# Issuing a block's row gather one step later, behind the previous block's store, on GpSimd's queue

## The chip, the cores and the metric

The kernel runs on one core of a Trainium2 chip. The metric is the device time of one execution in microseconds (us); lower is better. Five engines work beside each other, each with its own queue of instructions: TensorE (PE in the profile, its weight loads PEld), VectorE (DVE), ScalarE (ACT), GpSimd (POOL) and SyncE (SP). An engine takes its instructions in order and waits at one whose semaphore has not reached its count.

## The reference

A two-layer encoder trunk over 1024 tokens of width 1024, in float32. Layer 0 mixes tokens with windowed attention, layer 1 with differential attention. After each comes a mixture of experts: four groups of eight experts, the best group and its best two experts for each token.

```python
for i in range(DEPTH):
    hn = rmsnorm(x, norm_mix[i])
    x = x + (windowed_gqa_attention(...) if i % 2 == 0 else differential_attention(...))
    x = x + hierarchical_moe(rmsnorm(x, norm_ffn[i]), ...)
return rmsnorm(x, final_norm)

def expert_block(args):                       # 128 gathered rows, one expert
    xb, e = args
    hid = jax.nn.silu(xb @ w_gate[e]) * (xb @ w_up[e])   # 1024 -> 512
    return hid @ w_down[e]                               # 512 -> 1024
```

The change lies in the mixture alone, which is run twice, once per layer.

## The kernel before

**Blocks.** The routing stage writes the normed tokens to HBM (`hn_rows`), and makes a table that lists for each block of 96 slots (CAP) the tokens of one expert. 32 blocks are in use in each layer with these inputs, so 64 in all. `Experts.run` takes the blocks in turn. Every engine has its own program, and the order of each is written out by hand: `in_turn` (L1534 and on) runs step 0, step 1, a hardware loop over the middle steps and a last step; POOL before the change has a loop of its own.

**The work of step b, by engine.** Every product is done in three passes over high and low parts of both operands (`times`, L1622 to L1624), so ACT makes a high part (cast, L1503) and DVE a low part (subtraction, L1508) of every weight piece of 1 MB, six pieces a block.

- SP loads the weights of the next block piece by piece, each as soon as DVE has made the low part that frees its raw buffer.
- PE: gate product of block b into G; transposes of hid of block b-1 (`turn_h`); up product of b into U; transposes of the gathered rows of block b+1 (`turn_x`, L1635, from `xg` into XT); down product of b-1 into Y.
- ACT: Silu of G; high parts of the gate and the first up piece of b+1; `x_part` of b+1 (L1689, from XT); the second up piece; first down piece of b; `y_part` of b-1 (L1698, Y to `y`); second down piece.
- DVE: the low parts in the same order, with `x_part` of b+1 (L1732) and `gate_times_up` of b (L1743) between them.
- POOL: `gather` copies one column of the table to `pick` (L1586), waits until the transposes of the block before have emptied `xg`, and issues an indirect DMA that fetches 96 rows of 4 KB into `xg` (L1591). `store` waits for `y_part` and issues the DMA of `y` to HBM (L1597).

There is one buffer each of `xg`, `pick` and `y`. So the gather of block n can start once `turn_x` of block n-1 is over, and `turn_x` of block n, on PE ahead of the down product, waits for it to land.

**POOL's order before.** It issues the gathers of blocks 0, 1, 2 and 3, then the store of block 0, and in its loop for b from 2: gather of b+2, then store of b-1. The gather of n stands ahead of the store of n-3. Its last three stores come after the loop.

Of the kernel before, what the change touches and what calls it, by code (L numbers as in the profile page):

```python
# [69 lines left out]
def wait_apart(eng, sem, count, passed):  # L70


    eng.wait_ge(sem, count)
    eng.sem_inc(passed, 1)
# [1396 lines left out]
class Experts:  # L1471
# [39 lines left out]
    def run(self):  # L1511
# [3 lines left out]
        with ExitStack() as ctx:  # L1515
# [5 lines left out]
            pick = sb(f"{name}_pick", [CAP, 1], I32)  # L1521
# [15 lines left out]
            def steady_blocks(eng):  # L1537

                return eng.value_load(self.control[0:1, 0:1], min_val=EXPERTS - 3, max_val=ROWS - 3)

            def in_turn(eng, step):

                last = steady_blocks(eng) + 2
                step(0, True, False)
                step(1, False, False)
                with eng.Fori(2, last) as b:
                    step(b, False, False)
                step(last, False, True)
                return last

            with nc.Block() as block:
                @block.sync
                def _(sp):
                    def load(w, piece, b, expert):
                        sp.wait_ge(lo_done[w], 2 * b + piece - 1)
                        self.load(sp, w, piece, expert)

                    def expert_of(b):
                        return sp.value_load(self.control[0:1, bass.ds(b + 1, 1)], min_val=0, max_val=EXPERTS - 1)

                    last = steady_blocks(sp) + 2
                    for piece in range(2):
                        load(2, piece, 1, 1)
                    second = expert_of(2)
                    for w in range(2):
                        for piece in range(2):
                            load(w, piece, 2, second)
                    with sp.Fori(2, last) as b:
                        following, expert = expert_of(b + 1), expert_of(b)
                        for w in range(2):  # L1570
                            for piece in range(2):
                                load(w, piece, b + 1, following)
                        for piece in range(2):
                            load(2, piece, b, expert)

                    expert = expert_of(last)
                    for piece in range(2):
                        sp.wait_ge(lo_done[0], 2 * last + 1 + piece)
                        self.load(sp, 2, piece, expert, 0)

                @block.gpsimd
                def _(pool):
                    def gather(b):
                        if not (isinstance(b, int) and b == 0):
                            pool.wait_ge(gathered, 16 * b)
                        pool.tensor_copy(pick[:, :], self.table[:, b:b + 1] if isinstance(b, int) else self.table[:, bass.ds(b, 1)])\  # L1586
                            .then_inc(picked, 1)
                        if not (isinstance(b, int) and b == 0):
                            pool.wait_ge(x_turned, b)
                        wait_apart(pool, picked, b + 1, pick_seen)  # L1590
                        pool.indirect_dma_start(out=xg[:, :], out_offset=None, in_=self.hn_rows,  # L1591
                                                in_offset=bass.IndirectOffsetOnAxis(pick[:, :], 0)).then_inc(gathered, 16)

                    def store(b):
                        pool.wait_ge(y_copied, b + 1)
                        rows = self.out_rows.rearrange("(r c) n -> r c n", c=CAP)
                        pool.dma_start(rows[b] if isinstance(b, int) else rows[bass.ds(b, 1)].rearrange("r c n -> (r c) n"),  # L1597
                                       y[:, :]).then_inc(y_stored, 16)

                    last = steady_blocks(pool) + 2  # L1600
                    for b in range(4):
                        gather(b)
                        if b >= 3:
                            store(b - 3)
                    with pool.Fori(2, last - 1) as b:
                        gather(b + 2)
                        store(b - 1)
                    for b in (last - 2, last - 1, last):
                        store(b)

                    pool.wait_ge(y_stored, 16 * (last + 1))

# [213 lines left out]
```

## Time and profile before

| | us |
|---|---|
| median of 3 runs | 2654.52 (2650.67 to 2656.30) |
| the profiled execution, device time | 2650.67 |
| its span in the profile | 2649.0 |
| PE busy | 2327.3 (88%) |
| DVE busy | 1896.5 (72%) |
| ACT busy | 1550.3 (59%) |
| POOL busy | 331.2 (13%) |

Times in the views are from the start of the span. Busy time on POOL counts its own instructions; an indirect DMA's row is the time in which POOL issues it, and not the transfer, which ends later. In a timeline row the numbers are start, duration, engine, line, operation, output<-inputs and count; in brackets stand the engine's idle time before the row and what ended it. A row with x2 merges two instructions that follow each other, or that are issued in one stretch. A pick row whose idle time ended with a DMA of `m_xg` tells when the gather before it had landed, since L1586 waits for that.

### The profile page before, as it was taken

How to read it: one execution, taken by the hardware profiler on the slowest of the kernel's cores; microseconds unless marked ns; L12 is line 12 of the kernel's file. 1: busy time of each engine (PE TensorE's matmuls, PEld its weight loads, DVE VectorE, ACT ScalarE, POOL GpSimd, SP SyncE). 2: the span in 40 equal slices, each digit the busy share in tenths (PEclk: the TensorE clock that was granted, in tenths of full speed). 3: DMA queues.
4: the chain of work that ended last, by engine and by line, in shares of the span. 5: the costliest groups of instructions: out<-in, count | busy, mean ns of one | idle time of the engine just before them, and what ended most of it. 6: DMA issues, size and time to landing. Idle time of an engine off the chain costs nothing. (4 is left out here: it accounts for less than half of the span.)

```text
span 2649.0 us, 34467 instructions
## 1 busy us (share of the span) xinstructions
PE 2327.3 (88%) x11464; PEld 1759.8 (66%) x11464; DVE 1896.5 (72%) x2453; ACT 1550.3 (59%) x2036; POOL 331.2 (13%) x268
## 2 busy tenths in 40 slices
PE   7899989459999999929999999998955999999991
PEld 5666658447777776727787777776843777777771
DVE  6775572668988888858566676556266988898885
ACT  5554450437787777725555555555042787778772
POOL 0000020211222111030000000002021222122102
PEclk9999999779999999969999999999976999999996
DMA  3013020649999999852000000002154999999995
GB/s 120 25 52 98 24 72 32 212 151 390 393 404 397 395 392 401 348 172 88 24 24 24 24 24 24 0 24 72 32 197 149 378 403 396 397 396 402 396 369 210
DMA packets 129503, 538.49 MB, mean 203 GB/s; under 512 B 23233, under 2 KB 52033, under 8 KB 80289
## 3 DMA queue, kind: packets, MB, share of 16 engines
q1 hardware_dynamic: 110496, 470.62, 46.7%
q0 software_dynamic: 18944, 67.12, 7.3%
q8 instruction: 29, 0.48, 0.1%
q14 instruction: 34, 0.27, 0.0%
HBM read 487.50 MB, written 50.20 MB: 203 GB/s over the span
## 5 line engine op out<-in xcount | busy, mean ns | idle before, releaser
L1508 DVE TENSOR_TENSOR m_lo_gate<-m_raw_gate,m_hi_gate 128x2048 fp32r<-128x2048 f32 x128 | 289.1, 2289 | 99.6 <-ACT m_hi_gate L1503 99.5
L1503 ACT CAST m_hi_down<-m_raw_down 128x2048 fp32r<-128x2048 f32 x124 | 236.2, 1906 | 106.6 <-PEq L848 67.1
L1508 DVE TENSOR_TENSOR m_lo_down<-m_raw_down,m_hi_down 128x2048 fp32r<-128x2048 f32 x124 | 279.5, 2283 | 10.6 <-ACT m_hi_down L1503 10.2
L1508 DVE TENSOR_TENSOR m_lo_up<-m_raw_up,m_hi_up 128x2048 fp32r<-128x2048 f32 x124 | 283.1, 2283 | 4.8 <-ACT m_hi_up L1503 4.3
L1503 ACT CAST m_hi_gate<-m_raw_gate 128x2048 fp32r<-128x2048 f32 x132 | 246.7, 1906 | 17.9 <-DMA m_raw_gate<-in_moe_w_gate_dram 17.9
L1503 ACT CAST m_hi_up<-m_raw_up 128x2048 fp32r<-128x2048 f32 x128 | 244.5, 1912 | 18.0 <-DMA m_raw_up<-in_moe_w_up_dram 17.1
L1622 PE MATMUL m_G<-m_hi_gate,m_x_hi 128*96 128x512 f32 x512 | 206.2, 403 | 11.4 <-DVE m_x_lo L1732 11.3
L1591 POOL DMA_INDIRECT m_xg<-hn_rows,m_pick x64 | 154.7, 2417 | 417.9 <-PE m_XT L1635 403.0
L1622 PE MATMUL m_U<-m_hi_up,m_x_hi 128*96 128x512 f32 x512 | 205.2, 401 | 0.0
L1623 PE MATMUL m_G<-m_hi_gate,m_x_lo 128*96 128x512 f32 x512 | 204.9, 400 | 0.0
L1624 PE MATMUL m_G<-m_lo_gate,m_x_hi 128*96 128x512 f32 x512 | 202.9, 396 | 0.0
L1623 PE MATMUL m_U<-m_hi_up,m_x_lo 128*96 128x512 f32 x512 | 201.8, 394 | 0.0
L1624 PE MATMUL m_U<-m_lo_up,m_x_hi 128*96 128x512 f32 x512 | 200.2, 391 | 0.0
L1622 PE MATMUL m_Y<-m_hi_down,m_h_hi 128*96 128x512 f32 x496 | 198.0, 399 | 0.0
L1623 PE MATMUL m_Y<-m_hi_down,m_h_lo 128*96 128x512 f32 x496 | 195.8, 395 | 0.0
L1624 PE MATMUL m_Y<-m_lo_down,m_h_hi 128*96 128x512 f32 x496 | 194.2, 392 | 0.0
L1237 DVE CUSTOM_DVE_ANT_0 a_probs<-a_S,a_bias 128x1024 f32<-128x1024 f32 x128 | 151.6, 1222 | 38.2 <-PE a_S L1348 35.1
L1138 ACT ACTIVATE a_probs<-a_probs,a_neg 128x1024 f32<-128x1024 f32 x128 | 146.2, 1145 | 28.2 <-DVE a_neg L1242 28.2
L1369 PE MATMUL a_TO<-a_v_rows,a_mix 128*128 128x128 f32 x1024 | 131.7, 282 | 28.6 <-ACT a_mix L1183 28.6
L305 PE MATMUL a_S<-a1n_hi,a_w_hi 128*128 128x512 f32 x384 | 154.1, 401 | 0.0
L307 PE MATMUL a_S<-a1n_lo,a_w_hi 128*128 128x512 f32 x384 | 152.5, 397 | 0.0
L306 PE MATMUL a_S<-a1n_hi,a_w_lo 128*128 128x512 f32 x384 | 152.5, 397 | 0.0
(382 smaller groups left out, 4989.2 us busy)
## 6 DMA issues: line engine op xcount, KB each, us to landing
m_raw_gate<-in_moe_w_gate_dram SPq DMA_DIRECT2D x128, 1024.0 KB, 10.7
m_raw_up<-in_moe_w_up_dram SPq DMA_DIRECT2D x128, 1024.0 KB, 12.6
m_raw_down<-in_moe_w_down_dram SPq DMA_DIRECT2D x124, 1024.0 KB, 10.5
out_rows<-m_y POOLq DMA_DIRECT2D x64, 384.0 KB, 7.9
a1n_rows<-in_diff_w_qkv_dram SPq DMA_DIRECT2D x21, 512.0 KB, 5.3
out_rows<-a0n_gain SPq DMA_DIRECT2D x1, 8064.0 KB, 37.0
x_res<-in_x_dram SPq DMA_DIRECT2D x4, 1024.0 KB, 9.7
a0n_rows<-in_swa_w_o_dram SPq DMA_DIRECT2D x8, 512.0 KB, 3.3
```

The costliest lines, as they stand in the source:

```text
L305: pe.matmul(out, left[0], right[0], start=first, stop=False)
L306: pe.matmul(out, left[1], right[0], start=False, stop=False)
L307: return pe.matmul(out, left[0], right[1], start=False, stop=last)
L1138: last = act.activation(row, row, ACT.Exp, bias=neg2[:, i % 2, c:c + 1], accum_out=sum2[:, i % 2, c:c + 1])
L1237: dve.tensor_tensor_reduce(probs[:, i % 2, c, :].rearrange("p (a b) -> p a b", a=2), S[:, 2 * c:2 * c + 2, :], bias[:, at:at + T].rearrang ...
L1369: last = pe.matmul(O[:, i % 2, 0:VD], mixT[:, i % 2, k * P:(k + 1) * P], v_rows[:, k, :], start=(k == 0), stop=(k == KD - 1))
L1503: act.copy(self.hi[w][:, cut], self.raw[w][:, cut]).then_inc(self.hi_done[w], 1)
L1508: eng.tensor_tensor(self.lo[w][:, cut], self.raw[w][:, cut], self.hi[w][:, cut].bitcast(F32), ALU.subtract)\
L1591: pool.indirect_dma_start(out=xg[:, :], out_offset=None, in_=self.hn_rows, in_offset=bass.IndirectOffsetOnAxis(pick[:, :], 0)).then_inc(ga ...
L1622: pe.matmul(out[n], l_hi[:, rows], r_hi[:, cols], start=(k == 0), stop=False)
L1623: pe.matmul(out[n], l_lo[:, rows], r_hi[:, cols], start=False, stop=False)
L1624: last = pe.matmul(out[n], l_hi[:, rows], r_lo[:, cols], start=False, stop=(k == K - 1))
```

## The change

POOL's program is put into the form of the other engines' (`in_turn`). The gather of block b+1 stays ahead of the store of b-1 in the text of one step, which places it behind the store of b-2. Issue order on POOL before: g0 g1 g2 g3 s0 | g4 s1 | g5 s2 | ... ; after: g0 g1 | g2 s0 | g3 s1 | g4 s2 | ... with g for a gather with its pick and s for a store. The copy to `pick` and the indirect DMA are two helpers now, called one behind the other.

```diff
 
                 @block.gpsimd
                 def _(pool):
-                    def gather(b):
-                        if not (isinstance(b, int) and b == 0):
+                    def choose(b, first):
+                        if not first:
                             pool.wait_ge(gathered, 16 * b)
-                        pool.tensor_copy(pick[:, :], self.table[:, b:b + 1] if isinstance(b, int) else self.table[:, bass.ds(b, 1)])\
+                        pool.tensor_copy(pick[:, :], self.table[:, b:b + 1] if first else self.table[:, bass.ds(b, 1)])\
                             .then_inc(picked, 1)
-                        if not (isinstance(b, int) and b == 0):
+
+                    def gather(b, first):
+                        if not first:
                             pool.wait_ge(x_turned, b)
                         wait_apart(pool, picked, b + 1, pick_seen)
                         pool.indirect_dma_start(out=xg[:, :], out_offset=None, in_=self.hn_rows,
...
-                    last = steady_blocks(pool) + 2
-                    for b in range(4):
-                        gather(b)
-                        if b >= 3:
-                            store(b - 3)
-                    with pool.Fori(2, last - 1) as b:
-                        gather(b + 2)
-                        store(b - 1)
-                    for b in (last - 2, last - 1, last):
-                        store(b)
+                    def step(b, first, last):
+                        if not last:
+                            choose(b + 1, False)
+                            gather(b + 1, False)
+                        if not first:
+                            store(b - 1)
+                    choose(0, True)
+                    gather(0, True)
+                    last = in_turn(pool, step)
+                    store(last)
 
                     pool.wait_ge(y_stored, 16 * (last + 1))
```

## Rows read from the trace of the kernel before

**Rows 1.** Page, part 2: the DMA engines' busy share in 40 slices.

```profile
DMA  3013020649999999852000000002154999999995
```

**Rows 2.** Page, part 5: the gathers' issue on POOL.

```profile
L1591 POOL DMA_INDIRECT m_xg<-hn_rows,m_pick x64 | 154.7, 2417 | 417.9 <-PE m_XT L1635 403.0
```

**Rows 3.** Busy time by stretch, steady part of layer 0's mixture.

```profile
core 0: us, PE busy (x) PEld busy (x) DVE busy (x) ACT busy (x) POOL busy (x), PEclk, DMA share, GB/s
750.00:840.00 90.00, 90.00 (x435) 64.32 (x434) 80.40 (x52) 70.48 (x56) 18.02 (x15) 1.00 1.01 399
```

**Rows 4.** Timeline of PE: the transposes of two successive blocks.

```profile
803.58 0.82 PE L1635 MATMUL m_XT<-ident,m_xg 96*128 96x96 f32 x8
...
821.21 0.82 PE L1635 MATMUL m_XT<-ident,m_xg 96*128 96x96 f32 x8
```

**Rows 5.** Timeline of POOL over the same step.

```profile
805.41 2.87 POOL L1591 DMA_INDIRECT m_xg<-hn_rows,m_pick  x1 [6.84 <-PE m_XT L1635]
811.73 0.55 POOL L1597 DMA_DIRECT2D out_rows<-m_y  x1 [3.45 <-ACT m_y L1698]
816.18 0.18 POOL L1586 COPY m_pick<-m_table 96x1 int32 x1 [3.90 <-DMA m_xg<-hn_rows,m_pick]
823.04 2.87 POOL L1591 DMA_INDIRECT m_xg<-hn_rows,m_pick  x1 [6.67 <-PE m_XT L1635]
```

**Rows 6.** Timelines of ACT and DVE over the same step.

```profile
810.06 1.01 ACT L1698 COPY m_y<-m_Y 96x1024 f32<-96x1024 f32 x1
...
805.19 2.28 DVE L1508 TENSOR_TENSOR m_lo_up<-m_raw_up,m_hi_up 128x2048 fp32r<-128x2048 f32 x1
807.39 1.01 DVE L1732 TENSOR_TENSOR m_x_lo<-m_XT,m_x_hi 128x384 fp32r<-128x384 f32 x2
...
811.45 4.49 DVE L1508 TENSOR_TENSOR m_lo_down<-m_raw_down,m_hi_down 128x2048 fp32r<-128x2048 f32 x2
```

**Rows 7.** Timeline of POOL: the first two gathers of layer 0, the second of layer 1.

```profile
552.83 1.10 POOL L1591 DMA_INDIRECT m_xg<-hn_rows,m_pick  x1 [0.93 <-POOL m_pick L1586]
557.09 0.30 POOL L1586 COPY m_pick<-m_table 96x1 int32<-96x1 int32 x1 [3.17 <-DMA m_xg<-hn_rows,m_pick]
559.47 0.93 POOL L1591 DMA_INDIRECT m_xg<-hn_rows,m_pick  x1 [2.08 <-PE m_XT L1635]
567.05 0.18 POOL L1586 COPY m_pick<-m_table 96x1 int32<-96x1 int32 x1 [6.65 <-DMA m_xg<-hn_rows,m_pick]
...
2021.95 0.92 POOL L1591 DMA_INDIRECT m_xg<-hn_rows,m_pick  x1 [1.77 <-PE m_XT L1635]
2028.81 0.18 POOL L1586 COPY m_pick<-m_table 96x1 int32<-96x1 int32 x1 [5.94 <-DMA m_xg<-hn_rows,m_pick]
```

**Rows 8.** Busy time by stretch, around layer 0's second gather.

```profile
560.00:562.00 2.00, 1.76 (x4) 1.22 (x5) 0.18 (x1) 0.81 (x1) 0.40 (x1) 0.50 0.94 367
564.00:567.00 3.00, 3.00 (x10) 1.97 (x10) 0.00 (x0) 0.00 (x0) 0.00 (x0) 0.66 0.08 26
```

**Rows 9.** Timelines of POOL and DVE later in layer 0's mixture.

```profile
882.69 0.55 POOL L1597 DMA_DIRECT2D out_rows<-m_y  x1 [5.82 <-ACT m_y L1698]
884.94 2.16 POOL L1586 COPY m_pick<-m_table 96x1 int32 x1 [1.70 <-DMA m_xg<-hn_rows,m_pick]
...
900.55 0.55 POOL L1597 DMA_DIRECT2D out_rows<-m_y  x1 [6.04 <-ACT m_y L1698]
...
882.35 4.72 DVE L1508 TENSOR_TENSOR m_lo_down<-m_raw_down,m_hi_down 128x2048 fp32r<-128x2048 f32 x2
```

**Rows 10.** Timeline of PE: three matmuls that ended idle times, and two inside a slow stretch.

```profile
578.90 0.48 PE L1622 MATMUL m_G<-m_hi_gate,m_x_hi 128*96 128x512 f32 x1 [4.01 <-DVE m_x_lo L1732]
580.07 0.63 PE L1623 MATMUL m_G<-m_hi_gate,m_x_lo 128*96 128x512 f32 x1
580.50 0.63 PE L1624 MATMUL m_G<-m_lo_gate,m_x_hi 128*96 128x512 f32 x1
...
1130.60 0.46 PE L1622 MATMUL m_Y<-m_hi_gate,m_h_hi 128*96 128x512 f32 x1 [1.89 <-DVE m_h_lo L1737]
...
333.44 3.32 PE L746 MATMUL a_TO<-a_pT,a_v_rows 128*128 128x512 f32 x4 [2.13 <-ACT a_pT L569]
```

**Rows 11.** Busy time by stretch behind those three idle times (the clock is the third number from the right).

```profile
334.00:337.00 3.00, 3.00 (x6) 1.45 (x5) 2.44 (x4) 3.00 (x10) 1.36 (x1) 0.50 0.18 30
580.00:583.00 3.00, 3.00 (x8) 1.93 (x7) 2.01 (x2) 0.00 (x0) 0.00 (x0) 0.50 1.02 333
1131.00:1134.00 3.00, 3.00 (x15) 2.08 (x14) 0.00 (x0) 0.00 (x0) 0.00 (x0) 1.00 0.44 131
```

## The prediction

> **What bounds the kernel now.** I read the page first, for where the mixture lies and how full the DMA engines are; then the busy time by stretch inside it; then one step of it engine by engine; last the places where something like the new order already occurs. The page shows two long runs of slices in which the DMA engines are busy throughout: the mixtures of the two layers [rows 1]. The group of gathers counts 64, 32 for each layer [rows 2]. In a stretch of 90 us PE has no idle time and the DMA engines none either, at full TensorE clock [rows 3]. So nothing is to spare in either: each microsecond in which PE waits is a microsecond of the end.
>
> A step is short and regular. The transposes of one block's gathered rows start at 803.58 and those of the next at 821.21, 17.63 us later [rows 4]. I count from the first as time 0. The gather of the next block is issued from 1.83 to 4.70 (805.41 to 808.28), right behind those transposes, and has landed at 12.6 (the pick at 816.18 waited for it) [rows 5]. It is wanted at 17.63. **So the gather has 5.0 us of slack**, and that slack is what the change spends.
>
> **What the change does to the order.** It removes nothing: the same picks, gathers and stores, and the same bytes. Gathers 1 and 2 keep their place, since no store stands ahead of them in either order. From block 3 on, the gather of n is issued behind the store of n-3 where it was ahead of it. That is 29 gathers a layer (3 to 31), **58 in all**. The store waits for `y_part`, which waits for the down product, which PE runs behind the transposes. What is queued behind that waiting store is now the pick and the gather; who waits for them is `turn_x` on PE, and behind it in PE's queue the down product, whose copy the next store waits for. That is a closed ring: transposes, down product, copy, store, pick, gather, landing, next transposes. Where the ring is longer than 17.63 us, it sets the step, for all 58.
>
> **The length of the ring**, from time 0:
> - The copy of Y starts at 6.48 (810.06) and takes 1.01 [rows 6]; the store follows from 8.15 to 8.70 (811.73 to 812.28) [rows 5]. The transposes and the down product are in these 6.48.
> - The pick copy. Alone it takes 0.18 [rows 5]. But at 8.70 DVE is in its two subtractions for the down weights, 7.87 to 12.36 (811.45 to 815.94) [rows 6]. Such a one holds POOL's copy up: in the later stretch a pick that began inside a pair which ran to 887.07 took 2.16 and ended at 887.10 [rows 9]. The first of the pair ends near 10.12, and I let the pick end at 10.3. If it got in at once, it would end at 8.9.
> - From pick to gather 0.93 [rows 7]: the gather would start at 11.2. It is held up in the same way: now it begins at 805.41, 0.22 behind the start of a subtraction which ends at 807.47, and takes 2.87 where others take 0.93 [rows 5, 6, 7]. Its issue then ends 0.81 behind the subtraction's end, so here at 12.36 + 0.81 = **13.2**. Without any such hold it would be 8.9 + 0.93 + 0.93 = 10.8.
> - From the end of the issue to the landing there are three kinds of rows: 3.17 with nothing else in flight (553.93 to the pick at 557.09), 6.65 and 5.94 for the second gathers, which met weight loads that ran out (367 GB/s falling to 26) [rows 7, 8], and 7.9 in the saturated steady part (808.28 to 816.18) [rows 5]. Once the ring is longer than the step, the DMA engines have pauses: six weight pieces a step still come, but in a longer step. The load of the last down piece is under way as the gather is issued and the next gate piece is not wanted before some 17 us. That is like the second gathers, so I take their mean, **6.3**.
>
> Sum: 13.2 + 6.3 = **19.5 us** a step against 17.63, so 1.87 lost. Times 58 is 108 us. What is given back: in the later stretch of a layer the step was 17.86 (882.69 to 900.55) [rows 9], 0.23 more than PE needs; I estimate some 17 such steps, with ACT waiting for weights there, so 4 us. Net +104 us.
>
> The rule in the Trainium skill, SBUF — State Buffer, SBUF: two separate sides, says that a DVE operation with two SBUF inputs and a GpSimd operation that reads SBUF share a port pair by an exclusive lock, held for the whole instruction. By that rule the sum is the one above, with issue over at 13.2; without it the issue would be over at 10.8 and the step would be lengthened only if the landing takes over 6.8. The trace agrees on the pick of 2.16 and the gathers of 2.87 [rows 5, 9].
>
> There is a second reason that does not hang on DVE. Store and gather go through the same queue of POOL, and the gather's packets come behind the store's. Today store and gather are issued 6.3 us apart; then it will be one behind the other. If the queue serves them in order, a gather that is issued early gains little. I add nothing for it, since the row for the landing has no store ahead of it; it speaks for the upper side.
>
> **What hides the rest.** The gate and up products (11.4 us, from about 6.2 to 17.63) cover most of the ring's second half; without them the loss would be the whole of it. ACT and DVE come to the high and low parts of the x rows later by the stall, and with them to the second up piece and the down pieces, so SP's loads of these go out later too. The DMA engines have then had that much less to do per step, and the raw buffers are filled in time: no second loss.
>
> **The clock.** An idle time of 4.01 us on PE was followed by a stretch at 0.50 of full clock (1.2 GHz), with matmuls 0.43 us apart instead of 0.23; so was one of 2.13, while one of 1.89 was not [rows 10, 11]. 3 us at 0.50 cost 1.4 us of work. A stall of 1.87 is just under these; I take no fall, but each fall would lengthen the ring, as the down product is in it.
>
> **Rivals.**
> - *Saturated landing.* The weight loads keep the engines full while the gather flies, or the store ahead of it costs as much: 7.9 and not 6.3. Step 13.2 + 7.9 = 21.1, +3.5 x 58 - 4 = +199 us. For it: all steady rows today show it. Against: pauses must arise when the step grows.
> - *Clock falls too.* With a stall of 3.5 us, the clock falls in most steps, 1.4 or more each: +199 + 81 = +280 us. For it, the rows of 2.13 and 4.01.
> - *Small loss.* Landing 6.3, but the pick gets in between at once and only the gather is held, or DVE runs earlier: issue over at 11.5 to 12.4, +0.2 to +1.1 a step, +8 to +60 us.
> - *Not slower: the gather lands as if alone.* If the loads are out of its way, 3.17: 13.2 + 3.2 = 16.4 < 17.63. The ring fits, PE never waits, and only the late stretch's 0.23 x 17 = 4 us are left to win: -4 us, 2650. It decides at a landing of 4.4 us behind the issue. Against it: with PE never waiting the DMA engines stay full, and in no row did a gather under loads land in less than 5.94. The Trainium skill, DMA: Bandwidth & Descriptors, Anatomy of one DMA, fits a GpSimd-issued DMA by 2.0 us plus its bytes over 436e3 per us, an estimate of 2.9 us for these 384 KB, which would put the case here; the lone first gather (4.26 with its issue) is near it, the steady ones with 10.8 are not.
> - *No effect.* The store could be free so early that the order does not matter. It isn't: the store is issued at 8.15, the gather today at 1.83.
>
> **How the numbers follow.** The profiled execution took 2650.67 and the median is 2654.52, 3.85 more; I put the change on the median: 2654.5 + 104 = 2758. Chances: a step of 18.5 to 20.3 us, landing about 6.3 with few clock falls, 0.45 (2700 to 2805); saturated landing, 0.22 (2805 to 2860); with clock falls, 0.15 (over 2860); small loss, 0.12; fits or no effect, 0.06. The range leaves out half of the small losses and those of the clock falls that reach nearly every step: 2690 to 2900. Between no change and a measurable one I draw the line at 0.2%, about what a measurement of this kernel can tell. Faster 0.02, same 0.04, slower 0.94.
>
> **What would show it.** In the profile after: PE idle before L1635 by `m_xg` in about 58 steps, some 1.9 us each; the gather's start behind each store by about 3 us, and pick rows of more than 0.18; stretches with a DMA share of about 0.9 instead of 1.01; a step of about 19.5. The prediction is wrong on the small side if the gather's landing falls towards 4 us, and on the large side if it stays at 7.9 or the clock in the mixtures drops below 1.00.

## The result: 7.8% slower, twice the forecast loss

The changed kernel takes 2858.97 us (median of 4 runs, 2857.41 to 2868.94) against 2654.91 for the kernel before in the same comparison: a ratio of 1.0777, 95% interval 1.0755 to 1.0799. That is +204 us, where the prediction had +104. The direction and the mechanism were forecast; the size was off by a factor of two.

The page of the changed kernel, parts 1, 2 and 5 (busy time; slices; costliest groups):

```profile
span 2858.8 us, 34475 instructions
PE 2395.6 (84%) x11464; PEld 1795.3 (63%) x11464; DVE 1909.4 (67%) x2453; ACT 1548.9 (54%) x2036; POOL 338.5 (12%) x268
...
DMA  3031013389999999943000000011438999999985
...
L1637 PE MATMUL m_XT<-ident,m_xg 96*128 96x96 f32 x512 | 70.6, 294 | 153.6 <-DMA m_xg<-hn_rows,m_pick 153.6
...
L1593 POOL DMA_INDIRECT m_xg<-hn_rows,m_pick x64 | 158.3, 2473 | 66.8 <-POOL m_pick L1586 49.7
```

What PE waits for is plain: 153.6 us of idle time ahead of the transposes, ended by the gather's landing. Before, the group of gathers was itself waiting for PE's transposes, 403.0 us in total [rows 2]; now that wait has turned round. The other third of the loss does not show as idle time. PE's busy time has grown from 2327.3 to 2395.6, and the cause shows in the granted clock (third number from the right), 0.94 in the mixture where [rows 3] had 1.00; the DMA share fell only to 0.94:

```profile
core 0: us, PE busy (x) PEld busy (x) DVE busy (x) ACT busy (x) POOL busy (x), PEclk, DMA share, GB/s
750.00:840.00 90.00, 80.93 (x363) 56.68 (x362) 66.95 (x42) 57.97 (x47) 15.98 (x13) 0.94 0.94 333
```

The timelines of POOL, PE and ACT over two steps, which answer to [rows 4 to 6]:

```profile
809.68 0.55 POOL L1599 DMA_DIRECT2D out_rows<-m_y  x1 [15.20 <-ACT m_y L1700]
810.22 0.22 POOL L1586 COPY m_pick<-m_table 96x1 int32 x1
811.27 2.58 POOL L1593 DMA_INDIRECT m_xg<-hn_rows,m_pick  x1 [0.83 <-POOL m_pick L1586]
833.70 0.55 POOL L1599 DMA_DIRECT2D out_rows<-m_y  x1 [19.85 <-ACT m_y L1700]
834.24 0.21 POOL L1586 COPY m_pick<-m_table 96x1 int32 x1
835.29 2.59 POOL L1593 DMA_INDIRECT m_xg<-hn_rows,m_pick  x1 [0.83 <-POOL m_pick L1586]
...
801.38 0.79 PE L1637 MATMUL m_XT<-ident,m_xg 96*128 96x96 f32 x7 [1.55 <-DMA m_xg<-hn_rows,m_pick]
822.64 1.54 PE L1637 MATMUL m_XT<-ident,m_xg 96*128 96x96 f32 x8 [3.44 <-DMA m_xg<-hn_rows,m_pick]
844.76 0.88 PE L1637 MATMUL m_XT<-ident,m_xg 96*128 96x96 f32 x8 [1.53 <-DMA m_xg<-hn_rows,m_pick]
...
807.90 1.01 ACT L1700 COPY m_y<-m_Y 96x1024 f32<-96x1024 f32 x1 [0.94 <-PE m_Y L1626]
831.92 1.01 ACT L1700 COPY m_y<-m_Y 96x1024 f32<-96x1024 f32 x1 [0.94 <-PE m_Y L1626]
```

Two kinds of step take turns. In the first (801.38 to 822.64, 21.26 us) the copy of Y starts 6.52 after the transposes, the gather's issue ends at 12.47 (813.85), and the next transposes start 8.79 later, as soon as the rows have landed; PE has stood still for 3.44 us. In the second (822.64 to 844.76, 22.12 us) the eight transposes take 1.54 instead of 0.8 and the copy of Y comes only at 9.28: PE runs at half clock behind the long stall. The issue ends at 15.24, but the landing takes 6.88, so the stall is 1.53 and the clock stays up in the step after. Of the 58 steps 29 have the copy of Y at full clock and 29 at half clock.

```profile
822.00:825.00 3.00, 2.36 (x11) 2.07 (x12) 1.23 (x2) 0.79 (x3) 0.00 (x0) 0.50 1.02 412
825.00:828.00 3.00, 3.00 (x9) 1.95 (x8) 1.84 (x3) 1.87 (x2) 0.00 (x0) 0.50 0.98 399
```

I worked out the ring from the timelines of every kernel below, as the mean over the 58 rings (blocks 3 to 31 of both layers), each from the start of one block's transposes to the start of the next:

| kernel | copy of Y over | issue of gather over | issue to landing | issue to next transposes | step | PE waits for the landing, of 58 | median us |
|---|---|---|---|---|---|---|---|
| before | 7.80 | (4.27) | 7.83 | (13.39) | 17.66 | 0 | 2654.9 |
| changed | 8.53 | 13.53 | 7.61 | 7.73 | 21.26 | 58 | 2859.0 |
| e1, gather ahead of store | 8.54 | 13.10 | 6.81 | 7.96 | 21.06 | 30 | 2853.2 |
| e2, PE filled | 7.72 | 12.66 | 8.25 | 8.42 | 21.08 | 50 | 2852.5 |
| e4, pick ahead | 8.43 | 12.95 | 7.57 | 7.86 | 20.81 | 46 | 2840.6 |
| e5, store on ACT, wait kept | 8.29 | 12.66 | 8.16 | 8.36 | 21.02 | 48 | 2851.1 |
| e7, pick ahead and gather ahead | 8.48 | 12.31 | 7.50 | 8.67 | 20.98 | 30 | 2848.3 |
| e9, short down subtractions | 8.23 | 11.46 | 9.17 | 9.29 | 20.76 | 58 | 2831.0 |
| e10, e7 and short subtractions | 7.52 | 9.35 | 7.92 | 8.37 | 17.72 | 7 | 2656.0 |
| e6, half the weight bytes | 7.63 | 13.21 | 5.34 | 5.48 | 18.69 | 44 | 2712.4 |
| e11, e1 and half the weight bytes | 7.64 | 12.59 | 6.14 | 6.51 | 19.10 | 54 | 2737.0 |
| e12, store on ACT, no wait | 7.70 | (4.29) | 7.87 | (13.36) | 17.65 | 0 | 2649.2 |

The end of the issue and the column "issue to next transposes" add up to the step. Where PE waits, the transposes start 0.12 us behind the landing. Where it does not, the rows are there before PE is, and that column is not the landing alone (in brackets for the two open rings, and in half of the steps of e1 and e7). 58 x (21.26 - 17.66) = 209 us, and the spans differ by 2858.8 - 2649.0 = 209.8. So the mixtures' rings hold all of the loss. Of the 209, PE's idle time is 140 (153.6 less the 13.7 that stood ahead of the same transposes before, at each layer's start); the remaining 69 are matmuls at half clock, and PE's busy time is 68.3 us longer.

### The profile page after: what moved, and what is told of

Same layout as the page of the kernel before. It is cut to its first block and busy times, and to the rows that moved or that the text cites. A ratio compares the mean times of both kernels' runs of the same rounds, so it can differ in the third digit from the quotient of the medians.

```text
span 2858.8 us, 34475 instructions
## 1 busy us (share of the span) xinstructions
PE 2395.6 (84%) x11464; PEld 1795.3 (63%) x11464; DVE 1909.4 (67%) x2453; ACT 1548.9 (54%) x2036; POOL 338.5 (12%) x268
## 3 DMA queue, kind: packets, MB, share of 16 engines
q1 hardware_dynamic: 110496, 470.62, 46.8%
## 5 line engine op out<-in xcount | busy, mean ns | idle before, releaser
L1624 PE MATMUL m_Y<-m_hi_down,m_h_hi 128*96 128x512 f32 x496 | 219.2, 442 | 0.0
L1625 PE MATMUL m_Y<-m_hi_down,m_h_lo 128*96 128x512 f32 x496 | 214.9, 433 | 0.0
L1626 PE MATMUL m_Y<-m_lo_down,m_h_hi 128*96 128x512 f32 x496 | 211.6, 427 | 0.0
L1637 PE MATMUL m_XT<-ident,m_xg 96*128 96x96 f32 x512 | 70.6, 294 | 153.6 <-DMA m_xg<-hn_rows,m_pick 153.6
L1637 PEld LDWEIGHTS m_XT<-ident,m_xg 96*128 96x128 f32 x512 | 56.9, 168 | 180.7 <-issue 167.5
L1599 POOL DMA_DIRECT2D out_rows<-m_y x64 | 34.9, 545 | 1077.3 <-ACT m_y L1700 1057.7
```

The source lines that it names most:

```text
L1624: pe.matmul(out[n], l_hi[:, rows], r_hi[:, cols], start=(k == 0), stop=False)
L1625: pe.matmul(out[n], l_lo[:, rows], r_hi[:, cols], start=False, stop=False)
L1626: last = pe.matmul(out[n], l_hi[:, rows], r_lo[:, cols], start=False, stop=(k == K - 1))
L1637: last = pe.transpose(XT[:, half, k * CAP:(k + 1) * CAP], xg[:, kk * P:(kk + 1) * P], t.ident[0:CAP, 0:CAP])
```

## The experiments

Each was timed in three rounds against the kernel before on the same chip (e12 in five). Its medians there were 2654.8 (e1 to e4), 2659.0 (e5 to e7) and 2656.7 (e9 to e12). So the kernels are compared below by what each loses against the kernel before of its own comparison: changed 204.1 us, e1 198.4, e2 197.7, e4 185.8, e5 192.1, e7 189.3, e9 174.3, e6 53.4, e11 80.2.

**Is it the ring? (e3 and e12, one kernel timed twice)** ACT issues the store; POOL is left with picks and gathers in the changed kernel's order. The first part of the cut is POOL's step, the second ACT's.

```diff
                     def step(b, first, last):
                         if not last:
                             choose(b + 1, False)
                             gather(b + 1, False)
-                        if not first:
-                            store(b - 1)
...
                         if not (first or last):
                             split(2, b, 1)
+                        if not first:
+                            store(b - 1)
```

> Changed kernel with the store of y issued by ACT behind the second down piece, and GpSimd left with picks and gathers alone. Theory of the ring: the gather no longer waits for y, the ring is open, the step is 17.6 again: 2645 to 2665 us. Rival, it is the new form of GpSimd's program (loop, one gather less ahead) that costs: 2840 to 2860 us.

2647.93 us, ratio 0.9977 (0.9963 to 0.9992). The whole loss is gone, so POOL's new form costs nothing and the wait for y ahead of the gather costs everything. It was even a little faster than before, so it was timed again:

> The kernel with the store of y issued by ACT once more, against before in five rounds, since it was 0.23% faster in three. Its steps in the mixtures are as long as before (17.67 against 17.66 us), so the open ring alone says: no change that can be measured, 2648 to 2658 us. If the store's place in ACT's queue is worth something: 2640 to 2650 us.

2649.17 us, ratio 0.9970 (0.9958 to 0.9982): 0.3% faster than before, confirmed. The steps are as long as before, the stretch is as full, and yet the time is less. POOL's and ACT's timelines say where: the end of a mixture. First the kernel before (last copy of Y in layer 1, first gather of the final norm), then e12:

```profile
2596.50 1.01 ACT L1698 COPY m_y<-m_Y 96x1024 f32<-96x1024 f32 x1 [6.61 <-PE m_Y L1624]
...
2607.82 1.00 POOL L168 DMA_INDIRECT f_back<-out_rows,choice_slot  x1 [9.17 <-PEq L1430]
```

```profile
2596.97 1.01 ACT L1691 COPY m_y<-m_Y 96x1024 f32<-96x1024 f32 x1 [8.18 <-PE m_Y L1617]
2598.14 0.32 ACTq L1696 DMA_DIRECT2D out_rows<-m_y  x1
...
2604.93 0.95 POOL L168 DMA_INDIRECT f_back<-out_rows,choice_slot  x1 [56.54 <-PEq L1430]
```

A stretch of e12's mixture, as full as in [rows 3]:

```profile
750.00:840.00 90.00, 90.00 (x430) 64.14 (x429) 80.42 (x52) 71.09 (x57) 15.93 (x10) 1.00 1.01 398
```

From the last copy to the next stage's first gather it is 7.96 us instead of 11.32, 3.4 us less; in layer 0 it is 9.23 (1136.67 to 1145.90) instead of 12.20 (1136.48 to 1148.68), 3.0 less. The two are near the 7.6 us that the medians differ by. What part of them is the transfer and what the end of the stage was not taken apart.

**The wait or the place in the queue? (e1, e5)** e1 keeps the wait for y and puts pick and gather between it and the store:

```diff
+                        pool.wait_ge(y_copied, b)
                         if not last:
-                            choose(b + 1, False)
-                            gather(b + 1, False)
-                        if not first:
-                            store(b - 1)
+                            choose(b + 2, False)
+                            gather(b + 2, False)
+                        store(b - 1)
```

> Changed kernel, but on GpSimd the wait for the copied y stands first, then pick and gather, then the store: same wait, no store ahead of the gather in the DMA queue. Theory of the ring (the step is as long as transposes, down product, copy of y, pick, gather, landing): the wait is what counts, so it stays near the changed kernel, 2820 to 2860 us. Rival, the store ahead in the queue delays the gather's packets: the landing falls from about 7.8 to 6.3 us behind the issue, 58 x 1.5 = 87 us less, about 2770 us.

2853.19 us, ratio 1.0741 (1.0723 to 1.0759). As the theory of the ring said; but e1 changes more than the place in the queue. POOL and DVE in one of its steps:

```profile
811.88 4.59 POOL L1586 COPY m_pick<-m_table 96x1 int32 x1 [15.12 <-ACT m_y L1712]
817.31 0.94 POOL L1593 DMA_INDIRECT m_xg<-hn_rows,m_pick  x1 [0.84 <-POOL m_pick L1586]
...
811.95 4.49 DVE L1508 TENSOR_TENSOR m_lo_down<-m_raw_down,m_hi_down 128x2048 fp32r<-128x2048 f32 x2
```

Without the store's 0.55 ahead of it, the pick comes just as DVE's two down subtractions begin and is held by both, 4.59 us. So it is in 30 of the 58 steps, and the issue ends at 14.2 there. In the other 28 PE runs at half clock and never waits: the rows land 5.62 behind the issue, about 2 us before PE comes to the transposes. e1 alone therefore doesn't tell what the place in the queue is worth. e5 is e3 with the wait put back:

```diff
                             gather(b + 1, False)
+                        if not first:
+                            pool.wait_ge(y_copied, b)
```

> The kernel with the store issued by ACT, in which GpSimd still waits for the copied y at the place where the store stood. The ring is closed as in the changed kernel, but nothing stands ahead of the gather in GpSimd's DMA queue. Ring: the wait alone brings back most of the loss, over 2760 us. With the store in the queue counting for the landing: 7.7 falls to about 6.3, 58 x 1.4 = 81 us less than the changed kernel, 2770 to 2800 us; without: 2840 to 2860 us.

2851.07 us, ratio 1.0729 (1.0711 to 1.0747). e3 and e5 differ in that wait alone, and by 199 us (6.9 below and 192.1 above the kernel before): the wait is the cause. Taking the store out from ahead of the gather gains 6 us in e1 and 12 us in e5, far from the 80 of the rival.

**The clock (e2).** Eight matmuls a step into G, overwritten by the next block's product, ahead of the transposes:

```diff
                         if not last:
+                            pe.wait_ge(gated_done, b + 1)
+                            for i in range(8):
+                                k = 4 + i % 4
+                                pe.matmul(G[0:CAP, :], x_hi[:, k * CAP:(k + 1) * CAP], hi[1][:, k * HALF:(k + 1) * HALF],
+                                          start=True, stop=True)
                             turn_x(b + 1)
```

> Changed kernel plus eight matmuls a step on PE ahead of the transposes of the gathered rows, whose results are thrown away; they fill 1.84 us of the stall. Theory that the falls of the granted clock lengthen the ring (2.8 us in every second step): the clock stays 1.00 in the mixtures, steps become alike at some 20.5 us, 2780 to 2815 us. Rival, the clock falls cost nothing because they lie in time that is waited away: 2855 us or more.

2852.46 us, ratio 1.0739 (1.0716 to 1.0761). The clock and the equal steps came as expected; the time did not, it lies just below the rival's. By stretch:

```profile
750.00:840.00 90.00, 85.19 (x401) 59.67 (x400) 67.47 (x43) 59.22 (x49) 15.98 (x13) 1.00 0.95 340
```

The clock is 1.00 again, the steps are alike, the copy of Y is over at 7.72 and the issue at 12.66. But from the issue to the next transposes it is now 8.42 in place of 7.73, and the step is 21.08. The 69 us of half clock were real in PE's time, and yet taking them away gained 6: in the changed kernel a step with a slow down product issues its gather late, and the landing is shorter (6.88 against 8.79 in the two steps above). This holds for the changed kernel's ring; e7 below is another case.

**DVE's hold and the pick (e4, e7, e9, e10).** e4 puts the pick of the next block ahead of the store, e7 puts it ahead of the wait in e1. The cut is e4's:

```diff
                         if not last:
-                            choose(b + 1, False)
                             gather(b + 1, False)
+                            choose(b + 2, False)
```

> Changed kernel with the pick of the next block ahead of the store, so that only the gather stands behind it. Theory that pick, its 0.93 us to the gather and the hold by DVE's second down subtraction are real terms of the ring: the gather gets in between the two subtractions, the issue ends 2.6 us earlier, 58 x 2.6 = 151 us less, 2700 to 2760 us with the clock falls that go too. Rival, the landing is bound by the store and the weight loads in the DMA engines, so an earlier issue gains nothing: over 2830 us.

> Changed kernel with the pick ahead of the wait for y, and behind it the gather, then the store: the shortest ring that still waits for y. The gather starts at about 8.2 of the step, before or inside the first down subtraction of DVE, and its issue ends at 9.2 to 11.5 instead of 13.5; landing 6 to 7 us as in the kernel with the gather ahead of the store. Step 17.6 to 18.5: 2655 to 2710 us. Rival, an earlier issue only meets more of the weight loads and lands at the same time: over 2800 us.

e4: 2840.55 us, ratio 1.0700 (1.0683 to 1.0718); e7: 2848.27 us, ratio 1.0714 (1.0696 to 1.0732). Both far from what was expected of the terms and within the rivals' ranges, and e7's trace shows why. POOL and DVE:

```profile
939.22 4.78 POOL L1593 DMA_INDIRECT m_xg<-hn_rows,m_pick  x1 [8.87 <-ACT m_y L1713]
...
938.70 4.48 DVE L1508 TENSOR_TENSOR m_lo_down<-m_raw_down,m_hi_down 128x2048 fp32r<-128x2048 f32 x2
```

The gather starts 0.52 us into the first of two subtractions and is over at 944.00, 0.82 behind the end of the second (943.18): it does not get in between them. So it is in 30 of e7's 58 steps. The Trainium skill, SBUF — State Buffer, SBUF: two separate sides, has this as an exclusive lock between a DVE operation with two SBUF inputs and a GpSimd operation that reads SBUF, held for the whole instruction. The trace agrees on the hold, 4.78 us where 0.93 is the free length, and shows it over two subtractions in a row. In e4 the gather starts later in the step and is held by the second alone, 3.01 us, and its issue ends where it did in the changed kernel, 12.5 behind the transposes (845.65) at full clock:

```profile
855.14 3.01 POOL L1593 DMA_INDIRECT m_xg<-hn_rows,m_pick  x1 [0.72 <-issue]
```

In e7's other 28 steps the gather is not held, and the clock is the limit. POOL, PE and the stretch behind the stall:

```profile
963.59 0.94 POOL L1593 DMA_INDIRECT m_xg<-hn_rows,m_pick  x1 [10.31 <-ACT m_y L1713]
970.39 1.96 POOL L1586 COPY m_pick<-m_table 96x1 int32 x1 [5.31 <-DMA m_xg<-hn_rows,m_pick]
...
953.06 1.53 PE L1650 MATMUL m_XT<-ident,m_xg 96*128 96x96 f32 x8 [4.46 <-DMA m_xg<-hn_rows,m_pick]
972.82 0.82 PE L1650 MATMUL m_XT<-ident,m_xg 96*128 96x96 f32 x8
...
953.00:956.00 3.00, 2.94 (x12) 2.45 (x13) 0.85 (x2) 1.36 (x3) 0.18 (x1) 0.50 1.00 419
```

The rows have landed by 970.39, and PE, which had stood still for 4.46 us and then run at half clock, comes to them without a wait at 972.82, after a step of 19.75. Over the 28 steps the mean is 19.69 against the 17.65 of a PE without stalls, so half clock cost up to 28 x 2.0 = 57 us there, an estimate; e7 with PE filled was not tried.

e9 takes the hold away: from the second block on the down subtractions cover 128 of 2048 columns, the rest of the down weights' low parts staying old.

```diff
-                            self.low_part(dve, 2, b, 0)
-                            self.low_part(dve, 2, b, 1)
+                            for piece in range(2):
+                                dve.wait_ge(self.hi_done[2], 2 * b + piece + 1)
+                                cut = slice(piece * PIECE, piece * PIECE + 128)
+                                dve.tensor_tensor(lo[2][:, cut], self.raw[2][:, cut], hi[2][:, cut].bitcast(F32), ALU.subtract)\
+                                   .then_inc(lo_done[2], 1)
```

> Changed kernel in which DVE's two subtractions for the down weights cover 128 of 2048 columns from the second block on, so the low parts of the down weights are partly old: nothing long runs on DVE while GpSimd wants to pick and gather. Theory that DVE's hold sets the end of the issue: it comes at 11.0 to 11.7 of the step and not 13.5; with a landing of 7.7 as before that is 58 x 1.8 to 2.5 us less, 2715 to 2755 us. Rival, the landing is given by when the weight loads leave room: it lengthens by what the issue wins, over 2820 us.

2830.98 us, ratio 1.0639 (1.0609 to 1.0669). The issue ends 2.07 us earlier (11.46 for 13.53), as the theory said. The landing grows by 1.56 (9.29 for 7.73), as the rival said, and only the difference is won. The rival's reason, the weight loads, is not what the packets show. The records of POOL's DMA queue, counted off in order (112 to a transfer), give for the 58 rings the mean time from the end of the gather's issue:

| kernel | store's last packet starts | gather's first packet starts | landing |
|---|---|---|---|
| before | long over | 3.18 | 7.83 |
| changed | 2.11 | 3.16 | 7.61 |
| e9 | 4.34 | 4.43 | 9.17 |
| e10 | (store behind it) | 3.19 | 7.92 |

In the changed kernel DVE's hold delays the gather's issue so long that the store's packets have started before the gather's are due: its first packet comes as soon behind the issue as in the kernel before, with no store ahead. In e9 the gather is issued so soon behind the store that its packets wait for the store's; that is 1.25 of the 1.56 by which the landing grows. The store's place counts only once the hold is gone. Then e7 with the same short subtractions:

> The kernel with the pick ahead of the wait and the gather ahead of the store (2848 us), with the same short down subtractions. If the hold by DVE was what ate the early pick's gain, the issue now ends near 9.3, and with a landing of 7.7 to 8.4 the ring is 17.0 to 17.7, within PE's step: 2650 to 2680 us. If the landing follows the weight loads and not the issue: over 2780 us.

2655.99 us, ratio 0.9996 (0.9984 to 1.0008), within the first range: no loss left, with the wait for y still ahead of every gather.

```profile
906.08 0.93 POOL L1593 DMA_INDIRECT m_xg<-hn_rows,m_pick  x1 [6.67 <-ACT m_y L1713]
907.01 0.55 POOL L1599 DMA_DIRECT2D out_rows<-m_y  x1
914.89 2.16 POOL L1586 COPY m_pick<-m_table 96x1 int32 x1 [7.33 <-DMA m_xg<-hn_rows,m_pick]
923.71 0.93 POOL L1593 DMA_INDIRECT m_xg<-hn_rows,m_pick  x1 [6.67 <-ACT m_y L1713]
```

```profile
750.00:840.00 90.00, 90.00 (x432) 64.25 (x431) 59.05 (x50) 70.11 (x57) 18.16 (x15) 1.00 1.01 398
```

The first fence is POOL's timeline, the second the stretch. The gather lands 7.88 us behind its issue (907.01 to 914.89), while 9.35 + 7.88 = 17.2 lies within PE's 17.63. That is the ring's rule shown from the other side: the wait for y costs nothing once the ring fits in the step, and PE is full again. Against e9 pick and gather stand ahead of the store: with the hold gone, that is worth 175 us, where with the hold it was worth 6 (e1) or 15 (e7) of the changed kernel's 204. The 175 hold several terms at once: an issue over 2.11 earlier, a landing 1.25 shorter, and a clock of 1.00 in the stretch above, where PE has no idle time.

**The weight loads and the landing (e6, e11).** SP loads half of each piece, so most products use partly old weights:

```diff
-                        self.load(sp, w, piece, expert)
+                        k, cut = KH if w == 2 else KD, slice(piece * PIECE, piece * PIECE + PIECE // 2)
...
+                        sp.dma_start(self.raw[w][:, cut], rows[:, cut]).then_inc(self.raw_loaded[w][piece], 16)
```

> Changed kernel in which SP loads only the first half of each weight piece inside the mixtures, so the products of all but the first blocks use partly old weights: the order, the instructions and the store stay, the bytes of the weight loads are halved. Theory that the weight loads make the landing long (7.7 us in the mean, 6.3 predicted): it falls to 4 or 5 us, the ring to 12.5 + 4.5 = 17 us, which is within PE's 17.63, and the time returns to 2640 to 2690 us. Rival, the store ahead of the gather in GpSimd's queue makes it long: still over 2790 us.

2712.43 us, ratio 1.0214 (1.0196 to 1.0232), a little above what was expected of the loads and far below the rival.

```profile
750.00:840.00 90.00, 86.04 (x409) 60.46 (x408) 76.08 (x50) 67.29 (x54) 18.51 (x15) 1.00 0.69 211
```

With a DMA share of 0.69 it is 5.48 from the issue to the next transposes instead of 7.73, and the loss falls from 204 to 53 us. The store still stands ahead of the gather, so it is the weight loads and not the store's place that make the landing long: half of their bytes take off 2.25 of the 4.56 us by which 7.73 exceeds the 3.17 of the gather with nothing else in flight [rows 7]. That the other half would take the rest was not tried. e11 puts e1's order on top:

> Half the bytes in the weight loads (2712 us by itself) and the gather ahead of the store behind the same wait (2853 us by itself). If the store ahead is the rest of the landing once the weight loads are light, it falls from 5.5 to about 4, the ring under 17.63: 2650 to 2670 us. If the store ahead does not count: 2700 to 2720 us.

2736.96 us, ratio 1.0297 (1.0275 to 1.0319): slower than e6, a miss for both sides of the expectation. A step of e11 on POOL:

```profile
792.94 1.20 POOL L1589 COPY m_pick<-m_table 96x1 int32 x1 [13.78 <-ACT m_y L1715]
794.97 2.58 POOL L1596 DMA_INDIRECT m_xg<-hn_rows,m_pick  x1 [0.83 <-POOL m_pick L1589]
```

It is not the hold: a pick is held by both subtractions (over 3.5 us) in 7 of the 58 steps, against 13 in e6, and the issue ends earlier than in e6, at 12.59 and not 13.21. The landing is 0.80 us longer (6.14 for 5.34), with no store ahead of it. Why stays open.

## Why the prediction was wrong in size

- **The ring.** Right in place, order and count: 58 rings, closed by the store's wait for `y_part`. e3 against e5 shows it, and PE waits in all 58.
- **End of the issue: 13.2 predicted, 13.53 measured, for partly other reasons.** At full clock it is 12.47, near the upper end of the rival *small loss* (11.5 to 12.4), by that rival's reasons. DVE's rows in that step:

```profile
808.11 2.28 DVE L1508 TENSOR_TENSOR m_lo_down<-m_raw_down,m_hi_down 128x2048 fp32r<-128x2048 f32 x1
810.74 2.29 DVE L1508 TENSOR_TENSOR m_lo_down<-m_raw_down,m_hi_down 128x2048 fp32r<-128x2048 f32 x1 [0.35 <-ACT m_hi_down L1503]
```

  The pick was hardly held (0.22): it came at the end of the first subtraction and went into a pause of 0.35 us ahead of the second, for which ACT had the high part ready only then. The gather was held, as predicted, 2.58 us, until 0.82 behind the end of the second; but that end lies at 11.65 of the step (813.03) and not at 12.36. The remaining 1.06 of the mean is half clock, which the sum had at nothing. So that 13.2 is so near 13.53 is luck: one term 0.7 too long, another left out.
- **Landing: 6.3 predicted, 7.73 measured. This is the term that failed first.** I took the landing from the two second gathers [rows 7], because the DMA engines would have pauses as the step grew. In the mean they have few (share 0.94, against the forecast 0.9 and 1.01 before), and in the first kind of step none where the gather flies: the share from 813 to 822 is 0.95 to 1.01. The stretches, and SP's issues of the weight loads:

```profile
813.00:816.00 3.00, 3.00 (x17) 2.19 (x16) 0.59 (x2) 2.63 (x3) 0.85 (x1) 1.00 0.95 365
816.00:819.00 3.00, 3.00 (x14) 1.93 (x12) 2.74 (x2) 3.00 (x3) 0.00 (x0) 1.00 1.01 365
819.00:822.00 3.00, 0.20 (x1) 0.00 (x0) 3.00 (x2) 0.83 (x1) 0.00 (x0) 0.96 0.98 303
...
828.00:831.00 3.00, 3.00 (x14) 2.03 (x13) 2.21 (x2) 1.91 (x1) 0.00 (x0) 0.90 0.63 194
...
810.56 2.97 SPq L1499 DMA_DIRECT2D m_raw_down<-in_moe_w_down_dram  x2
822.98 6.57 SPq L1499 DMA_DIRECT2D m_raw_up<-in_moe_w_up_dram  x2
833.47 4.09 SPq L1499 DMA_DIRECT2D m_raw_down<-in_moe_w_down_dram  x2
```

  The pauses come at 828, ahead of the next store: the second up piece's load waits for a subtraction which waits for the late transposes. The down pieces' loads, 2 MB, wait for the down subtractions and so are issued where store and gather are: at 810.56 and 833.47, with the stores at 809.68 and 833.70. The steady row of 7.9 [rows 5], which I held for the bound, was the better value: 13.2 + 7.9 is the rival *saturated landing*, +199 us and 2854, to which I gave 0.22 (it has no half clock in it; e2, which has hardly any, comes to 12.66 + 8.42 = 21.08). The sentence "like the second gathers" compared the amount of traffic, and not when in the step it is issued.
- **The clock.** I took no fall, since a stall of 1.87 is under the 2.13 that had one behind it [rows 10, 11]. The stalls are long and short by turns, 3.44 and 1.53 in the two steps above, and a fall follows the long one. It put 1.06 on the issue, but e2 shows that without it the step is 21.08 instead of 21.26: the price of the falls in the end is 6 us, and not the +81 of the rival that has them on top of a saturated landing. Nor did the rows of 2.13 and 1.89 tell when it falls: from 750 to 840 e9 has a stall of 2.1 to 3.3 us in each step, and the clock there is 1.00 (from 920 to 1010 it is 0.92).
- **Sum.** Predicted 19.5, measured 21.26: landing +1.43, issue +0.33. 58 x 1.76 = 102 us, the gap between +104 and +204. The 4 us to be given back in the late stretch are inside the measured steps.
- **The lone landing.** The rival with 3.17 did not come: the shortest mean landing in any kernel here is 5.34, with half the weight bytes. The fit in the Trainium skill, DMA: Bandwidth & Descriptors, Anatomy of one DMA, gives an estimate of 2.9 us for these 384 KB; only the gather with nothing else in flight, 3.17, is near it.
- **DVE's hold and the queue** were right as mechanisms, but the single terms cannot be taken off one by one: taking off the hold alone gives back 30 us of the 120 that its 2.07 are worth by the sum. The store ahead in the queue, for which I added nothing, adds nothing to the gather's first packet in the changed kernel (3.16 against 3.18) and 1.25 us once the hold is gone.

Left open: what the store's bytes cost the landing beside their place in the queue (a store with fewer bytes was not tried), why the landing is longer in e11 than in e6, and what half clock costs where PE and not the landing ends the step.

## What to carry to other kernels

Before a wait is put ahead of a transfer, close the ring: from the instruction that the transfer lets go, through the wait, back to the transfer and its landing, and compare it with the step; below the step it is free (e10), above it each microsecond that is left when the terms have shifted counts in each step. Take the landing from a steady row of the same traffic, not from one at a stage's start, unless the moment at which the other loads are issued is the same. And when several terms of a ring wait for the same busy resources, do not add up what each removal would give: test the pair. A mean over steps can hide two kinds of step with different limits (e1, e7): look at single steps before a term is read from it.

## What was not expected of the hardware

- A GpSimd pick or gather that starts inside two DVE subtractions in a row is held to the end of the second (4.78 in e7, 4.59 us in e1), yet one that comes at the end of the first, with a pause of 0.35 us behind it, gets through at once (0.22).
- The bytes are the same in both kernels, but the packets of the weight loads' queue take 8% more of the engines' time: 46.7% of 2649.0 us are 1237, 46.8% of 2858.8 are 1338. A longer step thus did not free the engines in proportion. The first line is of the kernel before, the second of the changed one.

```profile
q1 hardware_dynamic: 110496, 470.62, 46.7%
q1 hardware_dynamic: 110496, 470.62, 46.8%
```

- Half clock in every second step, 69 us of PE time, cost only some 6 us in the changed kernel, since the transfer that PE waited for became shorter by nearly as much.
